# Value products split by query tile, and the softmax reciprocal moved one place forward on VectorE

### What is the reference?

```python
def one(args):                       # one block of 128 queries
    qn, qr = args
    s = (jnp.einsum('bqhd,bkhd->bhqk', qn, k_nope)
         + jnp.einsum('bqhr,bkr->bhqk', qr, k_rope)).astype(jnp.float32) * ATTN_SCALE
    p = jax.nn.softmax(s, axis=-1).astype(v.dtype)
    return jnp.einsum('bhqk,bkhd->bqhd', p, v)
...
mixed = jnp.concatenate([jax.nn.silu(g_mla) * attn,
                         jax.nn.silu(g_pool) * pool,
                         jax.nn.silu(g_conv) * conv], axis=-1)
y = x + gate[:, None] * (mixed @ w_out)
```

### What does the change do?

The value product of a pair is made in two halves of 128 columns, 12 matmuls each, the first half waiting for the even unit's transpose alone and the second for the odd unit's. Each weight tile of the values is therefore loaded twice per pair. On VectorE, the reciprocal of the pair `(u - 3) // 2` is issued ahead of the score pass of the odd unit `u`, no longer behind it.

```diff
             def values(l, p):
                 _, h, _ = unit(2 * p)
-                for kt in range(12):
-                    for s, v in at("pe", ("v out", l, kt), ("PT", l, 2 * p), ("PT", l, 2 * p + 1), ("recT", l, p)):
-                        e.wait_ge(s, v)
-                    ins = e.matmul(psG[6 + p % 2][:, 0:256], vtok[:, kt * 512 + h * 128:kt * 512 + (h + 1) * 128],
-                                   probT[p % 3][:, kt, :], start=(kt == 0), stop=(kt == 11))
+                for t in range(2):
+                    cols = slice(t * 128, (t + 1) * 128)
+                    for kt in range(12):
+                        for s, v in at("pe", ("v out", l, kt), ("PT", l, 2 * p + t), ("recT", l, p)):
+                            e.wait_ge(s, v)
+                        ins = e.matmul(psG[6 + p % 2][:, cols], vtok[:, kt * 512 + h * 128:kt * 512 + (h + 1) * 128],
+                                       probT[p % 3][:, kt, cols], start=(kt == 0), stop=(kt == 11))
                 ins.then_inc(sig("pe_o", ("Ofull", l, p)), 1)
@@
             def attention(l):
                 for u in range(NU):
+                    if u > 2 and u % 2 == 1:
+                        reciprocal(l, (u - 3) // 2)
                     scores_out(l, u)
                     if u == 5:
                         ramp_pieces_out(l)
-                    if u > 2 and u % 2 == 1:
-                        reciprocal(l, (u - 3) // 2)
                     if u >= 6 and u % 2 == 0:
                         finish(l, (u - 6) // 2)
                 reciprocal(l, 15)
```

### What does the profiler show before the change?

The page is one execution under the profiler, slowest core; times in us unless marked ns, Lnnn a source line. Parts: engine busy times, 40 slices in busy tenths (PEclk is TensorE's granted clock), DMA queues, the critical chain, the costliest instruction groups (busy, mean ns, idle before and its releaser), DMA issues.

```text
span 466.3 us, 9279 instructions; the slowest of 8 cores (461.5 to 466.3 us)
## 1 busy us (share of the span) xinstructions
PE 422.9 (91%) x2996; PEld 222.7 (48%) x2996; DVE 316.9 (68%) x515; ACT 248.2 (53%) x385; POOL 98.5 (21%) x195
## 2 busy tenths in 40 slices
PE   0539999899999899999999899999999999999992
PEld 0214464645454355555554344744443455555582
DVE  1327607767766989997337626748866999995477
ACT  0810019542326888887327768131228988885352
POOL 0640001412534022223302000000504122221000
PEclk9978999999999999999999999999999999999998
DMA  7999999999699899999877984173493999999037
GB/s 192 221 163 168 174 184 164 164 168 187 118 147 166 128 200 204 190 174 188 134 134 129 148 147 77 33 192 57 79 162 56 148 209 189 182 203 159 1 115 248
DMA packets 120495, 71.07 MB, mean 152 GB/s; under 512 B 104576, under 2 KB 108672, under 8 KB 118784
## 3 DMA queue, kind: packets, MB, share of 16 engines
q0 software_dynamic: 11760, 32.38, 43.6%
q1 hardware_dynamic: 108256, 38.05, 41.7%
q10 hardware_dynamic: 432, 0.04, 0.1%
HBM read 69.54 MB, written 6.82 MB: 164 GB/s over the span
## 4 chain that ended last, share of the span: by engine, by line
PE 58%; DMA 12%; ACT 12%; issue 6%; SPq 6%; DVE 5%; POOL 0%; ACTq 0%; DVEq 0%; POOLq 0%
PE psS L489 18%; PE psS L673 8%; ACT work L883 7%; SPq L1597 5%; DMA work<-work 5%; PE psO L489 5%; PE psO L660 4%; DMA work<-w_mod 4%; PE psS L567 3%; DMA xT_s<-xT 2%; PE psS L430 2%; PE psS L533 2%; PE psS L613 2%; PE psS L345 2%; DVE xT_s L1266 1%
## 5 line engine op out<-in xcount | busy, mean ns | idle before, releaser
L1220 DVE CUSTOM_DVE_ANT_1 work<-psS,maskb_s 128x1536 f32<-128x1536 f32 x64 | 111.8, 1750 | 13.7 <-PE psS L627 7.2
L489 PE MATMUL psS<-hT,ring 128*128 128x512 bf16 x440 | 102.5, 379 | 3.1 <-DVE work L1191 1.9
L883 ACT ACTIVATE work<-work,lowest 128x1536 bf16<-128x1536 f32 x52 | 81.7, 1572 | 13.3 <-DVE lowest L1220 13.0
L489 PEld LDWEIGHTS psS<-hT,ring 128*128 128x128 bf16 x440 | 42.0, 98 | 52.9 <-issue 5.0
L613 PE MATMUL psS<-knT,qnT 128*128 128x512 bf16 x192 | 51.9, 381 | 0.0
L660 PE MATMUL psO<-work,hT 128*128 128x256 bf16 x384 | 47.1, 272 | 3.3 <-DMA work<-work 3.0
L660 PEld LDWEIGHTS psO<-work,hT 128*128 128x128 bf16 x384 | 36.9, 98 | 16.7 <-issue 8.1
L673 PE MATMUL psS<-mixT,ring 128*128 128x512 bf16 x176 | 39.8, 379 | 0.0
L627 PE MATMUL psS<-krall,qrT 64*128 64x512 bf16 x192 | 34.0, 380 | 3.8 <-DVE lowest L1220 2.7
L840 ACT ACTIVATE mixT<-psS,bias 128x512 bf16<-128x512 f32 x13 | 8.4, 691 | 51.7 <-DVE bias L981 43.5
L1466 POOL TENSOR_TENSOR work<-work,mixT 128x256 f32<-128x256 f32 x32 | 21.5, 671 | 56.3 <-ACT work L890 54.7
(11 more groups left out here) (196 smaller groups left out, 667.9 us busy)
## 6 DMA issues: line engine op xcount, KB each, us to landing
ring<-w_in POOLq DMA_DIRECT2D x9, 1024.0 KB, 11.6
work<-w_mod POOLq DMA_DIRECT2D x27, 256.0 KB, 9.9
xT_s<-xT SPq DMA_DIRECT2D x8, 512.0 KB, 11.5
ring<-w_out POOLq DMA_DIRECT2D x4, 1024.0 KB, 11.2
mslot<-w_mod POOLq DMA_DIRECT2D x13, 256.0 KB, 12.3
ring<-w_in POOLq DMA_DIRECT2D x4, 512.0 KB, 11.5
ckvT_out<-work SPq DMA_DIRECT2D x4, 512.0 KB, 6.4
yT<-xT_s SPq DMA_DIRECT2D x4, 512.0 KB, 3.1
```

What stands on the lines that cost most here:

```text
L489: ins = e.matmul(psG[b], slot[:, k * w + off:k * w + off + 128], hT[:, k, hsl(half)], start=(k == 0), stop=(k == 7))
L883: e.activation(out=prob[u % 5], in_=ssb[u % 2], func=AF.Exp, scale=-1.0, bias=lowest[:, u % 4:u % 4 + 1], accum_out=sums[:, u % 4:u % 4 + ...
L1220: e.tensor_tensor_reduce(out=ssb[u % 2].rearrange("p (a b) -> p a b", a=6), in0=psS[u % 2][:, :].rearrange("p (a b) -> p a b", a=6), in1=m ...
```

### How long did it take before?

| | |
|---|---|
| median of 3 runs | 468.15 us (466.11 to 468.31) |
| the profiled execution | 467.9 us, span 466.3 us on its slowest core (461.5 to 466.3 us over the 8) |
| PE (TensorE matmul) busy | 422.9 us, 91% |
| PEld (TensorE weight load) busy | 222.7 us, 48% |
| DVE (VectorE) busy | 316.9 us, 68% |
| ACT (ScalarE) busy | 248.2 us, 53% |
| POOL (GpSimd) busy | 98.5 us, 21% |
| granted TensorE clock, mean over the span | 0.98 to 0.99 of full speed |

### What happened to the run time?

Run time stayed within half a per cent, up by 0.39%.

The changed kernel took 468.95 us (median of 22 runs) against 467.82 us for the kernel before (22 runs). The ratio is 1.0039, 95% interval 1.0026 to 1.0053: slower by 0.4%, or 1.8 us. (Executions disturbed by a lower clock on one die are left out of all ratios and means.) The profiled execution took 468.81 us, its spans 462.6 to 467.3 us.

What follows compares the result with a forecast made beforehand. The prediction took VectorE as nearly full where the change acts, with some room on TensorE. It summed 468.15 + 0.7 - 1.0 - 0.9 to about 467.0 us, 8 times in 10 between 463.5 and 469.5.

Steps and rivals of the forecast that it cites:

- The weight loads: TensorE's value product: 24 matmuls of 128 columns take about 1.36 us against 1.31, about 0.7 us more at the end.
- The rival: On TensorE: doubled weight loads not hidden, 0.08 us per 128-column matmul, 10 us more, 478 us; slower by over 0.5%: 0.14.
- The earlier start of the value product: Value products: half a pair, 0.68 us, runs ahead of the second transpose; waits of 3.3 us shrink, 1.0 us gained.
- The reciprocal: On VectorE: its 0.16 us, ahead of the odd unit, falls into waits for the rotary matmuls; 0.9 us gained.

### Why was the prediction wrong?

The forecast was 467.0 us, 1.2 us less than before: +0.7 us for the doubled weight loads, -1.0 us for value products that start behind their first transpose, -0.9 us for a reciprocal that hides in VectorE's wait. The kernel became 0.39% slower (interval 0.26 to 0.53%), 468.95 us against 467.82. The time lay inside the range and within 0.5%; the direction was wrong. That the range held was luck, as neither of the two gains came.

**The main cause: the DMA transposes had no room, and the change made the value products wait for them longer.** The wait rose from 2.75 to 4.69 us on the mean of the cores, and the two stretches of score passes grew with it, by 1.81 us; within each profile a core with 1 us more of this wait had stretches longer by about 1 us. When half of every transpose was left out, in both kernels, the value products hardly waited any more (0.03 and 0 us), and the same change made the mean of the eight cores' spans 1.15 us shorter (460.06 to 458.91 us), where with full transposes it was longer by about 1.8 us (ratio 1.0039 of the slowest core). Leaving the half out took no instruction from TensorE or VectorE. By the slowest core alone the halved pair can't be told apart, 463.12 and 462.45 us.

**The weight loads: right in mechanism, priced a little too high.** The step said that 24 matmuls of 128 columns run at 0.057 us each with their weight loads hidden, 0.05 us more per pair, 0.7 us at the end. They took 1.34 us against 1.31, 0.03 us more per pair, and with halved transposes the split alone lengthened the attention stages by 0.56 us in the profiles and the mean span by 0.6 +- 0.4 us. The rival, 0.08 us per matmul and 478 us, didn't happen.

**The earlier start of the value product: this step failed.** It took the waits for transposes, 3.3 us in all, as gaps before fixed landing times, which a product in two halves could fill with half its work. But a landing time isn't fixed when the transposes run one behind another. With the split alone the share of transposes that were queued behind another went from 69% to 96%, their mean time from 1.82 to 1.95 us, their landing from 8.7 to 9.9 us after the score pass of their unit, and the value matmuls waited 3.20 us instead of 2.75. The mean span grew by 1.2 us, 0.6 of it with the transposes out of the way as well; the rest, 0.6 +- 0.7 us, would be the part of the transposes, and is not clear of noise by itself. Shown is that the gain of 1.0 us didn't come.

One likely reason for the longer transposes was not in the sum at all. 384 more matmuls with their weight loads are 768 more instructions, and these came as three more 16 KB packets by DMA (29 instead of 26). In the profiles of the two kernels every transpose over 2.3 us overlapped an instruction packet (75 of 75 before, 100 of 100 after; with the reciprocal alone moved 84 of 87), and one beside a 16 KB packet took 2.38 us against 1.67 for the others before the change, 2.73 against 1.69 after. That the packets are what stretches these transposes is read from this coincidence. How much of the loss is theirs stays open: adding instructions that do no work was tried, but two waits on a long reached semaphore behind each value matmul made a product of 1.47 us take 2.20 us and the kernel 4.2% slower, which hid any effect of the packets.

**The reciprocal: right where the transposes have slack, and a failed step too in this kernel.** The step said that 0.16 us on VectorE moves into time spent waiting for the rotary matmuls, worth 0.9 us. With halved transposes VectorE's wait for these matmuls did fall, from 4.4 to 1.1 us, and the move alone shortened the mean span by 1.4 us (460.06 to 458.67), and 1.23 us by the stages of the profiles. With full transposes the same move lengthened it by 0.8 us (463.16 to 463.98), as the value matmuls' wait for transposes went from 2.75 to 5.24 us. One reading is that a VectorE with less to wait for asks for the transposes earlier than they can land, which would take the gain back; it is argued and not shown. Why more than the gain is lost, about 2 us against 1.2 to 1.4, wasn't found. Neither the mean transpose (1.85 us against 1.82) nor its landing (9.0 us after the score pass against 8.7) moved much. This wait needs no added instructions: there were 26 packets as before.

**What was overlooked in the profile before.** The page and the chain of waits had the warning: in the second layer the chain ran through one transpose after another from 402 to 417 us and then 5.97 us to a landing, and in the two attentions a transpose took 1.82 us on the mean of the cores and one queued behind it began 0.13 us later on average, out of the 2.03 us in which a unit passed (126.1 us for 62 steps from pass to pass). That is 96% of the time: a second bound here, not a wait to be filled. The prediction balanced TensorE against VectorE and never priced this third bound. Leaving half of the transposes out shortened the kernel by 3.2 us of mean span (463.28 to 460.06).

### What carries over to other kernels?

Before counting on filled waits, ask whether what is waited for is itself in a queue: set the time of one item plus its gap against the time in which one is asked for. Where the two are as close as here (1.95 and 2.03 us), treat the queue as a bound and the gain of faster engines around it as doubtful. To test it, take the disputed load away in both variants: here halved transposes turned two losses into one small loss (0.6 us) and one gain (1.4 us). Count added instructions too, since they come by DMA: 768 of them were three packets of 16 KB.

### What did the runs show of the hardware?

- A 128-column bf16 matmul with a new 128x128 weight load each time ran every 0.056 us (24 in 1.34 us), against 0.109 us for 256 columns (12 in 1.31 us): doubling the number of weight loads cost 2%.
- A wait on a semaphore that has long been reached isn't free in TensorE's queue. Two behind each matmul of 256 columns turned a record of 1.47 us for twelve matmuls into 2.20 us, 0.03 us per wait. With four, twelve matmuls lasted 4.74 us (core 0, from 184.77 us), 0.07 us per wait, the kernel took 571.43 us, and the granted clock of its cores was 0.92 to 0.95 where the other profiled executions had 0.98 to 0.99.
- A transpose of 128x1536 bf16 took 1.67 us on its queue with no 16 KB instruction packet beside it and 2.38 us with one (kernel before); one of half the size took 1.21 and 1.49 us. Whether the packet causes the difference was not tested. The time from issue to landing fell with the size as well. Of the kernel before, and then of the halved kernel with both parts:

```profile
DMA to landing us min/median/max: 3.7/4.3/7.7
```

```profile
DMA to landing us min/median/max: 2.7/2.8/5.1
```

- A reciprocal of 128x2 held the next score pass up for less than its own 0.16 us, as the pass starts before it ends. In these rows of the halved kernel with the reciprocal moved (timeline: start us, duration us) the pass begins 0.14 us after the reciprocal's start:

```profile
391.85 0.17 DVE L1230 RECIPROCAL rec<-sums 128x2 f32<-128x2 f32 x1
391.99 1.76 DVE L1220 CUSTOM_DVE_ANT_1 work<-psS,maskb_s 128x1536 f32<-128x1536 f32 x1
```

  In its old place in the kernel before the distance was 0.08 us:

```profile
386.44 0.16 DVE L1230 RECIPROCAL rec<-sums 128x2 f32<-128x2 f32 x1
386.52 1.74 DVE L1220 CUSTOM_DVE_ANT_1 work<-psS,maskb_s 128x1536 f32<-128x1536 f32 x1
```
